# Pair scores inside 32-token blocks as 32x32 products on four column groups, and coarse levels on the columns they need

### Which function is being tuned?

```
b = cumsum(logf)
decay = exp(where(causal, b[t] - b[s], -inf))
a[t, s] = sum over channels of q[t] * k[s] * decay[t, s]
o = a @ v + (q * exp(b)) @ S0
S = exp(b_end) * S0 + (k * exp(b_end - b)).T @ v
```

### What does the change do?

For pairs within 32 tokens (levels 0 to 4 and the diagonal) each product is made for one group of 32 tokens: 32 stationary and 32 moving columns, written to the 32 partitions of the group. Level 6 is made for its two groups of keys with 64 queries each, level 5 for its two groups with 32 queries each. A prompt block has 28 products in place of 8, in one PSUM bank in place of two; the sample tokens have 8 of 32x32 in place of 4 of 64x64. VectorE masks and adds 6 products of 32 columns for both blocks at once, spreads the result over the block with one multiplication by a block mask, and copies the coarse levels. A constant named `room` keeps the width of the constants.

```diff
--- before.py
+++ after.py
@@ -60,6 +60,7 @@
 COPIES = 32
 BIAS_DMAS = 2 * (P // COPIES) + 2 * H
 HEAD_STEPS = 37
+FINE = (0, 1, 2, LV, 3, 4)
 
 
 def parameter_rows(A):
@@ -74,7 +75,7 @@
 
 CONST = {}
 _at = 0
-for _name, _cols in (("ident", 128), ("ones", 128), ("level", 8 * 128), ("level_s", 4 * 64), ("causal", 512),
+for _name, _cols in (("ident", 128), ("ones", 128), ("level", 6 * 32), ("blocks", 128), ("room", 960), ("causal", 512),
                      ("causal_new", 8), ("other_seq", 64), ("dist", NDIST), ("heads_of", 128),
                      ("w_place", 512), ("spread", 1024), ("scan_keep", T), ("seq_of", 8)):
     CONST[_name] = (_at, _cols)
@@ -94,13 +95,13 @@
     put("ident", np.eye(P))
     put("ones", np.ones((P, P)))
     s, t = np.meshgrid(np.arange(P), np.arange(P), indexing="ij")
-    lev = np.zeros((P, 8, P))
-    for l in range(LV):
+    put("blocks", s >> 5 == t >> 5)
+    s, t = s[:, 0:32] % 32, t[:, 0:32]
+    lev = np.zeros((P, 6, 32))
+    for i, l in enumerate(FINE):
         same = (s >> (l + 1)) == (t >> (l + 1))
-        lev[:, l] = same & (((s >> l) & 1) == 0) & (((t >> l) & 1) == 1)
-    lev[:, 7] = s == t
+        lev[:, i] = s == t if l == LV else same & (((s >> l) & 1) == 0) & (((t >> l) & 1) == 1)
     put("level", lev)
-    put("level_s", lev[:NS, [0, 1, 2, 7], :NS])
     q = np.arange(P)[:, None, None] + P * np.arange(2)[None, :, None]
     put("causal", np.where(np.arange(SEQ)[None, None, :] <= q, 0.0, NEG))
     row = np.arange(NS)
@@ -206,8 +207,7 @@
             return consts[0:rows, o:o + n]
 
         ident, ones = const("ident"), const("ones")
-        level = const("level").rearrange("p (l t) -> p l t", l=8)
-        level_s = const("level_s", NS).rearrange("p (l t) -> p l t", l=4)
+        level, blocks = const("level"), const("blocks")
         causal = const("causal").rearrange("p (a k) -> p a k", a=2)
 
 
@@ -308,7 +308,8 @@
         vh = take(3, P)
         lev = take(LV, T)
         levq = take(LV, T)
-        a_m = take(8, P)
+        a_m = take(2 * 6 * 32)
+        a_c = take(2 * 32)
         a_T = take(3, P)
         eb = take(T)
         qb = take(T)
@@ -987,6 +988,16 @@
                         last = mm(out, w_hi[:, j % 2, k, :], h_lo[:, k, :], start=False, stop=k == KD - 1)
                     last.then_inc(N.slab_used, 1)
 
+                def fine_levels(out, count, groups):
+
+                    for i in range(count):
+                        kk, qq = (lev[:, FINE[i]], levq[:, FINE[i]]) if FINE[i] < LV else (f_k, hq)
+                        for x in groups:
+                            g, c = 32 * (x % 4), slice(32 * x, 32 * x + 32)
+                            last = mm(out[g:g + 32, 32 * i:32 * i + 32], kk[:, c], qq[:, c], start=True, stop=True,
+                                      skip_group_check=True)
+                    return last
+
                 project_one(1)
                 project_one(2)
                 project_one(3)
@@ -1000,15 +1011,14 @@
 
                 pe.wait_ge(N.qk_ready, k1)
                 for b in range(2):
-                    c = slice(b * P, (b + 1) * P)
-                    for l in range(LV + 1):
-                        kk, qq = (lev[:, l, c], levq[:, l, c]) if l < LV else (f_k[:, c], hq[:, c])
-                        last = mm(bank(2 + 2 * b + l // 4)[:, (l % 4) * P:(l % 4 + 1) * P], kk, qq, start=True, stop=True)
-                    last.then_inc(N.a_mm, 1)
-                for l in range(LVS + 1):
-                    kk, qq = (lev[:, l, SEQ:T], levq[:, l, SEQ:T]) if l < LVS else (f_k[:, SEQ:T], hq[:, SEQ:T])
-                    last = mm(bank(6)[0:NS, l * NS:(l + 1) * NS], kk, qq, start=True, stop=True)
+                    for g, l, at, w in ((0, 6, 224, 64), (1, 6, 224, 64), (2, 5, 192, 32), (0, 5, 192, 32)):
+                        s0 = b * P + 32 * g
+                        t0 = b * P + 64 if l == 6 else s0 + 32
+                        mm(bank(2 + b)[32 * g:32 * g + 32, at:at + w], lev[:, l, s0:s0 + 32], levq[:, l, t0:t0 + w],
+                           start=True, stop=True, skip_group_check=True)
+                    last = fine_levels(bank(2 + b), 6, range(4 * b, 4 * b + 4))
                 last.then_inc(N.a_mm, 1)
+                fine_levels(bank(6), 4, range(8, 10)).then_inc(N.a_mm, 1)
                 pe.wait_ge(N.v_evac, KVH + k1)
                 for m, (t0, rows) in enumerate(TOK):
                     last = tr(bank(7)[0:rows, m * P:(m + 1) * P], ke[:, t0:t0 + rows], ident)
@@ -1601,16 +1611,28 @@
                 V.tensor_tensor(qb[:, P:SEQ], eb[:, P:SEQ], hq[:, P:SEQ], ALU.mult).then_inc(N.qk_ready, 1)
                 low(3)
 
-                for b in range(3):
-                    rows, nl, w = (P, LV + 1, P) if b < 2 else (NS, LVS + 1, NS)
-                    src = (bank(2 + 2 * b, 2) if b < 2 else bank(6)[0:NS, 0:nl * NS]).rearrange("p (l t) -> p l t", l=nl)
-                    am = a_m.rearrange("p l t -> p (l t)")[0:rows, 0:nl * w].rearrange("p (l t) -> p l t", l=nl)
-                    dve.wait_ge(N.a_mm, it * 6 + 3 * e + b + 1)
-                    st.then(V.tensor_tensor(am, src, level if b < 2 else level_s, ALU.mult))
-                    last = V.tensor_reduce(a_T[0:rows, b, 0:w], am.rearrange("p l t -> p t l"), AX.X, ALU.add)
-                    if b < 2:
-                        st.then(last)
-                last.then_inc(N.aT_ready, 1)
+                def pairs(rows, nb, nl, src, out):
+
+                    am = a_m[0:rows, 0:nb * nl * 32].rearrange("p (b l t) -> p b l t", b=nb, l=nl)
+                    lv = level[0:rows, 0:nl * 32].rearrange("p (o l t) -> p o l t", o=1, l=nl).broadcast_to([rows, nb, nl, 32])
+                    st.then(V.tensor_tensor(am, src.rearrange("p b (l t) -> p b l t", l=nl), lv, ALU.mult))
+                    ac = a_c[0:rows, 0:nb * 32].rearrange("p (b t) -> p b t", b=nb)
+                    st.then(V.tensor_reduce(ac, am.rearrange("p b l t -> p b t l"), AX.X, ALU.add))
+                    ng = rows // 32
+                    return V.tensor_tensor(out.rearrange("p b (g t) -> p b g t", t=32),
+                                           ac.rearrange("p b (o t) -> p b o t", o=1).broadcast_to([rows, nb, ng, 32]),
+                                           blocks[0:rows, 0:rows].rearrange("p (o g t) -> p o g t", o=1, t=32)
+                                           .broadcast_to([rows, nb, ng, 32]), ALU.mult)
+
+                dve.wait_ge(N.a_mm, it * 4 + 2 * e + 1)
+                both = bank(2, 2).rearrange("p (b x) -> p b x", b=2)
+                st.then(pairs(P, 2, 6, both[:, :, 0:192], a_T[:, 0:2]))
+                V.tensor_copy(a_T[0:64, 0:2, 64:128], both[0:64, :, 224:288])
+                for g in (0, 64):
+                    V.tensor_copy(a_T[g:g + 32, 0:2, g + 32:g + 64], both[g:g + 32, :, 192:224])
+                dve.wait_ge(N.a_mm, it * 4 + 2 * e + 2)
+                pairs(NS, 1, 4, bank(6)[0:NS, 0:4 * 32].rearrange("p (o x) -> p o x", o=1), a_T[0:NS, 2:3, 0:NS])\
+                    .then_inc(N.aT_ready, 1)
                 low(4)
 
                 dve.wait_ge(N.gate_log, k1)
```

### Where does the old version spend its time?

How to read it: one execution, slowest core, us unless ns; L and a number is a source line. 1 busy time by engine, 2 the same in 40 slices (tenths; PEclk the granted TensorE clock), 3 DMA queues, 4 the chain that set the end, 5 groups by cost and what they waited for, 6 DMA issues and landing times.

```text
span 2825.6 us, 46743 instructions
## 1 busy us (share of the span) xinstructions
PE 2747.6 (97%) x18664; PEld 2605.9 (92%) x18664; DVE 1673.1 (59%) x2357; ACT 1083.1 (38%) x1363; POOL 198.3 (7%) x293
## 2 busy tenths in 40 slices
PE   8999999899999999999998999989999999999998
PEld 7999787799999999999898967989999999999997
DVE  5564663387877877878637342375565555554334
ACT  5332454344434444444434233342322222243324
POOL 0103211011111101110100000000000000000000
PEclk9999999999999999999999999999999999999999
DMA  9646646755545545545474584645555555545554
GB/s 289 174 125 172 213 161 205 228 146 139 147 135 154 145 135 151 149 130 156 121 208 117 174 339 165 155 142 149 148 148 148 148 148 148 144 133 149 148 152 142
DMA packets 693412, 457.84 MB, mean 162 GB/s; under 512 B 13646, under 2 KB 661422, under 8 KB 687342
## 3 DMA queue, kind: packets, MB, share of 16 engines
q1 hardware_dynamic: 681008, 414.25, 51.4%
q0 software_dynamic: 8608, 28.06, 3.5%
q10 hardware_dynamic: 3712, 14.35, 1.3%
HBM read 429.91 MB, written 26.72 MB: 162 GB/s over the span
## 4 chain that ended last, share of the span: by engine, by line
PE 93%; DVE 4%; ACT 2%; DMA 1%; issue 1%; ACTq 0%; POOL 0%; POOLq 0%; DVEq 0%; SPq 0%
PE psum L592 20%; PE psum L597 20%; PE psum L594 20%; PE psum L841 4%; PE psum L1236 3%; PE psum L1237 3%; PE psum L1238 3%; PE psum L1006 2%; PE psum L846 2%; PE psum L984 1%; PE psum L1131 1%; PE psum L987 1%; PE psum L980 1%; PE psum L702 1%; PE psum L1192 1%
## 5 line engine op out<-in xcount | busy, mean ns | idle before, releaser
L592 PE MATMUL psum<-x_high,w_high 128*128 128x320 f32 x3808 | 1131.5, 312 | 7.3 <-ACT w_high L1929 7.3
L594 PE MATMUL psum<-h_low,w_high 128*128 128x320 f32 x3344 | 984.9, 309 | 0.0
L1276 DVE TENSOR_TENSOR w_low<-ring,w_high 128x2048 fp32r<-128x2048 f32 x292 | 676.2, 2316 | 310.4 <-ACT w_high L1929 310.0
L1929 ACT ACTIVATE w_high<-ring 128x2048 fp32r<-128x2048 f32 x294 | 561.8, 1912 | 726.1 <-PE psum L597 560.6
L592 PEld LDWEIGHTS psum<-x_high,w_high 128*128 128x128 f32 x3808 | 715.5, 188 | 12.6 <-ACT w_high L1929 8.6
L594 PEld LDWEIGHTS psum<-h_low,w_high 128*128 128x128 f32 x3344 | 629.1, 188 | 2.7 <-issue 1.0
L597 PE MATMUL psum<-x_high,w_low 128*128 128x320 f32 x3808 | 597.4, 309 | 0.0
L597 PEld LDWEIGHTS psum<-x_high,w_low 128*128 128x128 f32 x3808 | 568.5, 188 | 0.0
L1236 PE MATMUL psum<-y_high,w_down_high 128*128 128x320 f32 x704 | 217.9, 309 | 3.3 <-DVE w_low L1849 1.7
L1238 PE MATMUL psum<-y_high,w_low 128*128 128x320 f32 x704 | 216.3, 307 | 0.0
L1237 PE MATMUL psum<-y_low,w_down_high 128*128 128x320 f32 x704 | 216.2, 307 | 0.0
(11 more groups left out here) (409 smaller groups left out, 2989.3 us busy)
## 6 DMA issues: line engine op xcount, KB each, us to landing
ring<-in_w_in SPq DMA_DIRECT2D x128, 1024.0 KB, 5.5
ring<-in_w_up SPq DMA_DIRECT2D x88, 1024.0 KB, 5.6
ring<-in_w_down SPq DMA_DIRECT2D x64, 704.0 KB, 4.7
ring<-in_w_xk SPq DMA_DIRECT2D x16, 1024.0 KB, 5.6
ring<-in_w_xv SPq DMA_DIRECT2D x16, 1024.0 KB, 5.1
ring<-in_w_out SPq DMA_DIRECT2D x16, 1024.0 KB, 5.9
ring<-in_w_xq SPq DMA_DIRECT2D x16, 1024.0 KB, 5.8
ring<-in_w_xo SPq DMA_DIRECT2D x16, 1024.0 KB, 5.8
```

Source lines behind the costliest of these rows:

```text
L592: mm(out, w_hi[:, j % 2, k, :], x_hi[:, k, :], start=k == 0, stop=False)
L594: mm(out, w_hi[:, j % 2, k, :], lo[:, k, :], start=False, stop=False)
L1276: V.tensor_tensor(w_lo[:, j], ring[:, j], w_hi[:, j % 2].bitcast(FP32), ALU.subtract).then_inc(N.slab_lo, 1)
L1929: F(w_hi[:, j % 2], ring[:, j], ACT.Copy).then_inc(N.slab_hi, 1)
```

### How fast was the old version?

| | |
|---|---|
| median of 3 runs | 2823.9 us (2821.45 to 2825.63) |
| the profiled execution | 2827.19 us, span 2825.6 us |
| TensorE matmul busy | 2747.6 us, 97% of the span |
| VectorE busy | 1673.1 us, 59% |
| ScalarE busy | 1083.1 us, 38% |
| chain that ended last | TensorE 93%, VectorE 4%, ScalarE 2%, DMA 1% |
| granted TensorE clock | 0.988 over the span |

### Did it help?

The kernel needs nearly the same time, 0.34% less.

The changed kernel takes 2816.1 us as the median of 20 runs (2808.2 to 2822.2), the kernel before 2824.7 us beside it (20 runs). The ratio is 0.9966 with a 95% interval of 0.9956 to 0.9977: 0.34% faster, some 8.6 us. The profiled execution took 2812.1 us, span 2810.4 us.

The account below looks back on a forecast made before the run. TensorE was taken to bound the recurrence: 4.18 us removed and 2.8 us added save 1.4 us a head, 22 us over 16 heads, perhaps a microsecond more at the ends, giving 2801 us, range 2780 to 2823 us.

Parts of the forecast that it names:

- TensorE bounds the recurrence, VectorE's savings are off the path: Loop over heads: TensorE busy all 51.46 us, VectorE 11 us spare; VectorE's savings off the path except a little in the last head.
- Removed: 4.18 us a head: Scores on TensorE: 16 matmuls of 128x128 (3.57 us) and 4 of 64x64 (0.61 us) go from each head.
- Added: 128 records at 22 ns, 2.8 us: Scores on TensorE: 64 small matmuls per head, estimated between 17 ns (weight loads) and 36 ns (whole row) a record.
- side case, 12 ns and 2782 us: Scores: if records follow each other at 12 ns, 2.6 us a head is saved and the kernel takes 2782 us.
- Nothing else moves: Unstated step: the prediction priced removed and added score records, plus perhaps a microsecond at the ends, and no other TensorE cost.
- The other side: a stretch of 256 short instructions that can't be fed, 40 ns a record, 2839 us: Scores would take 5.1 us a head, 0.9 us more than before; chance of slower by over 0.2%: 0.10.
- 2801 us, 0.8% faster: Whole kernel: predicted time, range 2780 to 2823 us; chance of faster by over 0.2%: 0.79.

### Why was the prediction right in direction and wrong in size?

Main cause of the outcome: TensorE saves 2.64 us in each of 16 heads, 42 us, and gives 28 us of it back at the six turns back of its loop, because the loop body has grown from 1542 to 1894 instructions and has to be loaded again in each turn. With the turns back removed (TensorE's loop written out, nothing else changed) the changed kernel took 2788.5 us, 38 us under the kernel before; the kernel before with its loop written out took 2829.4 us and gained nothing. The reverse holds as well: the kernel before, lengthened to 1894 instructions with products that nobody reads, took 2870.4 us, of which 14 us are their work and 30 us the stalls. With 1638 instructions it took 2861.4 us and lost 29 us at the turns back; when these same 1638 instructions began 100 instructions later, and so touched seven blocks of 256 instructions and not eight, it took 2828.1 us and had no stall.

- *TensorE bounds the recurrence, VectorE's savings are off the path.* Right. TensorE was busy for all of the 51.46 us of a head and is busy for all of the 48.83 us of an undisturbed head. VectorE's masked sums fell from 7.5 to 3.5 us (2.5 was forecast), and no wait of TensorE changed with it.
- *Removed: 4.18 us a head.* Right; this was read from the chain.
- *Added: 128 records at 22 ns, 2.8 us.* This term was mis-sized. They take 1.53 us, 12 ns each. The 17 ns between weight loads in the four-group product of before were taken as near the floor. They were not: that product moves 128 columns, and with 32 columns moving the records follow at 10 to 12 ns. (That its matmuls held the loads back is the likely reason and was not tested.) The 107 ns for a record, from which the prediction had each column group fully kept busy, stand in no run: the 128x128 products follow each other at 112 ns, and 4 x 107 ns are 0.43 us of the 0.57 us that the row shows. A head therefore saves 2.64 us and not 1.4, all heads 42 us and not 22. The prediction's own side case, 12 ns and 2782 us, is what the changed kernel with its loop written out nearly shows with 2788.5 us.
- *Nothing else moves.* This is the step that failed, and it was never put into words. The change was priced by its records alone. It also adds 352 instructions to a loop body of 1542, and the place where that has to be paid is not where the instructions stand but where the loop turns back.
- *The other side: a stretch of 256 short instructions that can't be fed, 40 ns a record, 2839 us.* The right resource at the wrong place. The dense stretch was fed without a gap, at 12 ns a record. The supply of instructions failed at the turn back, and it failed just as much with 96 added instructions as with 352.
- *2801 us, 0.8% faster.* The measured 2816.1 us lie within the range of 2780 to 2823, but the gain is 8.6 us where some 23 were forecast. That the time lies in the range is luck: two errors of opposite sign, +20 us of gain and -28 us of stalls, nearly cancelled.

The warning could have been had before the change: the kernel before loads no instructions at all between 700 and 1200 us of its loop, which means that the body just stays loaded, and that body ended a quarter of a block short of touching an eighth.

The Trainium skill has a rule for this. "Runtime: NRT & Kernel Launch", section "Instruction fetch mechanics", says that TensorE's instruction memory holds 128 KiB, 2048 instructions, filled in blocks of 16 KiB, and that a taken branch whose target isn't in the current window of two pages forces a fetch before execution can go on. The packets of 16 KB and the stalls at the turns back agree. The two pages do not: a loop that touched seven blocks turned back without loading a packet. The capacity of 128 KiB would be eight blocks, and a body of 1638 instructions that touched eight stalled. The loops that stalled loaded one packet more in a turn than the blocks they touched (60 in six turns with nine touched, 54 with eight). If a loop that fits also keeps one block beyond its end, seven and one make the eight; that is a reading of these counts, and no run tested it.

What stays open: the stalls and the savings of the one traced execution give 13.8 us, while the medians of 20 runs differ by 8.6 us (6.5 to 12.4 by the interval). The choice of the traced executions accounts for the difference of 6.5 us between the traces' 15.1 us and the medians' 8.6: that of the kernel before took 2.5 us more than its median, that of the changed kernel 4.1 us less. Why the executions of the changed kernel spread from 2808 to 2822 us is open. The traced one had a granted clock of 0.988 where the median of the 20 is 0.985; the four runs of the changed kernel with its loop written out all had 0.988. In the trace the clock fell behind two of the six turns back (last section); that it falls behind more of them in other executions, and what that costs, was not measured.

### What carries over to other kernels?

When a change trades few large instructions for many small ones inside a loop, count the instructions of the loop body on that engine, in blocks of 256 from the start of its program, beside their durations. The profile shows the matter by itself: no instruction packets inside a loop means that it stays loaded, and "issue" right behind the turn back means that it doesn't. The stall is a step and no slope, so a loop on the wrong side of it can be written out, shortened by a few instructions, or moved by some instructions ahead of it. Written out and moved were tried here, the latter in one run.

### What did the runs show of the hardware?

- Instruction blocks: TensorE's loop ran without a stall when it touched seven blocks of 256 instructions (bodies of 1542 and 1638 instructions) and lost 28 to 30 us over six turns back when it touched eight or nine (1638 and 1894). One turn back of the changed kernel costs 4.0 to 6.3 us, at 48.8 us a head. The written-out loop loads 7 packets for each pair of heads, and its heads take the same 48.81 us.
- Small products on four column groups: 88 plain float32 records of 32 stationary and 32 moving columns, added to the kernel before, took 0.89 us, 10 ns each. "TensorE: Matmul & The Clock Gate" in the Trainium skill, section "Back-to-back issue gap", gives an issue floor of about 25 ns for isolated matmuls of 1 to 64 columns; the 10 ns measured here, with four column groups in turn, are less than half of that.
- The clock: behind the two waits of 1.77 and 2.49 us in the third turn back, the granted clock fell for 3.7 us, and in the fourth, behind one wait of 2.89 us, for 3.4 us. The windows before, in and after the first of these, and the one in the second:

```profile
853.90:857.90 4.00, 1.55 (x10) 1.55 (x11) 3.77 (x5) 0.00 (x0) 2.00 (x1) 0.99 0.19 39
857.93:861.60 3.67, 3.67 (x17) 3.67 (x16) 0.00 (x0) 0.00 (x0) 0.03 (x1) 0.55 0.37 110
862.00:866.00 4.00, 4.00 (x29) 4.00 (x29) 1.27 (x1) 2.60 (x3) 0.00 (x0) 1.00 0.59 166
956.80:960.20 3.40, 3.40 (x15) 3.40 (x14) 3.10 (x7) 0.00 (x0) 0.35 (x1) 0.50 0.23 56
```

The granted clock is the third value from the end: 0.55 and 0.50, the lower level of 1.2 GHz for most or all of the window, and the projection's matmuls follow each other at 0.27 us and not at 0.15. TensorE had been busy for 1.55 of the 4.00 us ahead of the first fall. Each fall costs some 1.7 us, but not always on top: the third head behind a turn back took 55.1 us, the fourth 53.5 us, no more than the four without a fall (52.8 to 53.4), for it has no second wait. So a fall behind the second wait comes on top of the stall, and one behind the first takes the place of the second wait or of most of it. The kernel before with 44 or with 12 products more bears this out: the clock was at 0.50 or 0.51 for 3.4 us behind five of the six turns back, and the six cost 29.7 and 29.0 us, hardly more than the 28.4 us here.
